# Another order for the first loads and the first units of a decoder trunk

## The diff under test

Three things are moved; the computation is the same. On SyncE's queue, token blocks 2, 3 and 4 wait for weight tiles 1 and 3 (counted from 0) and for token block 3. On GpSimd's queue, weight tiles 1 and 2 wait for both halves of the first token block, tile 3 for the second block, and the output weights for the third. In the order of steps, three units of the first block stand ahead of the second norm, and the fourth unit stands between its fourth and fifth normalization; the later norms keep their places.

```diff
@@ ffn_head, s == 0
-        for tb in range(1, NTB):
-            early = tb > 1
+        for m in first[:3]:
+            yield "up", 0, m, 0
+        for st in norm1(0, 1):
+            yield st
+        for st in n2(0, 1, 0, 4):
+            yield st
+        yield "up", 0, first[3], 0
+        for st in n2(0, 1, 4, 8):
+            yield st
+        for tb in range(2, NTB):
             yield "up", 0, first[0], tb - 1
-            if not early:
-                yield "up", 0, first[1], 0
             for c in range(4):
                 yield "sq", 0, tb, c
-            yield "up", 0, first[1 if early else 2], tb - 1
+            yield "up", 0, first[1], tb - 1
             for c in range(4):
                 yield "nm", 0, tb, c, 7
                 yield "sq", 0, tb, c + 4
             for c in range(4, KD):
                 yield "nm", 0, tb, c, 7
             yield "rt", 0, tb, 7
-            if early:
-                yield "up", 0, first[2], tb - 1
+            yield "up", 0, first[2], tb - 1
             for st in n2(0, tb):
                 yield st
             yield "up", 0, first[3], tb - 1
@@ gpsimd, win
+                        if s == 0 and m == 1:
+                            q.wait_ge(x_in[0], 0)
+                            q.wait_ge(x_in[4], 0)
+                        elif s == 0 and m == 3:
+                            q.wait_ge(x_in[1], 0)
@@ gpsimd, wout
+                    elif s == 0 and m == 0:
+                        q.wait_ge(x_in[2], 0)
@@ sync
             for tb in range(1, NTB):
-                q.wait_ge(win_in[tb if tb > 1 else 0], (0, tb if tb > 1 else 0))
+                if tb < 3:
+                    q.wait_ge(win_in[2 * tb - 1], (0, 2 * tb - 1))
+                else:
+                    q.wait_ge(x_in[2], 0)
                 q.go(e.dma_start(out=HT0[:, :, ts(tb)], in_=xT_v[:, :, ts(tb)])).then_inc(*x_in[tb].up(0))
```

## The program it belongs to

```python
def rmsnorm(x, g):
    xf = x.astype(jnp.float32)
    y = xf * lax.rsqrt(jnp.mean(xf * xf, axis=-1, keepdims=True) + EPS)
    return (y * g.astype(jnp.float32)).astype(x.dtype)

def swiglu_ffn(u, w_in, w_out):          # w_in 1024 x 5632, w_out 2816 x 1024
    gate, up = jnp.split(u @ w_in, 2, axis=-1)
    return (jax.nn.silu(gate) * up) @ w_out

for l in range(2):
    if l == 1:
        k1, k2, v = shared_kv(h, kv_norm, w_kv, cos, sin)
    h = h + 0.5 * swiglu_ffn(rmsnorm(h, ffn1_norm[l]), ffn1_w_in[l], ffn1_w_out[l])
    u = rmsnorm(h, mix_norm[l])
    h = h + (rglru_block(u, ...) if l == 0 else diff_attn_layer(u, k1, k2, v, ...))
    h = h + 0.5 * swiglu_ffn(rmsnorm(h, ffn2_norm[l]), ffn2_w_in[l], ffn2_w_out[l])
return rmsnorm(h, final_norm)
```

## Baseline

| | |
|---|---|
| time, median of 3 runs | 2880.52 us (lowest 2880.12) |
| profiled execution | 2880.96 us, span of its slowest core 2879.4 us |
| spans of the 8 cores | 2870.8 to 2879.4 us |
| PE busy | 2632.9 us, 91% of the span |
| VectorE, ScalarE, GpSimd busy | 48%, 34%, 10% |
| first 20 us | PE busy 0.00 us |
| 20 to 50 us | PE busy 2.17, 5.08 and 9.84 us in each 10 us |

### Its profile

How to read it: one execution, slowest core, us unless ns; L and a number is a source line. 1 busy time by engine, 2 the same in 40 slices (tenths; PEclk the granted TensorE clock), 3 DMA queues, 4 the chain that set the end, 5 groups by cost and what they waited for, 6 DMA issues and landing times.

```text
span 2879.4 us, 34043 instructions; the slowest of 8 cores (2870.8 to 2879.4 us)
## 1 busy us (share of the span) xinstructions
PE 2632.9 (91%) x13588; PEld 1245.8 (43%) x13832; DVE 1393.0 (48%) x2341; ACT 966.8 (34%) x1826; POOL 301.6 (10%) x580
## 2 busy tenths in 40 slices
PE   5999999787789999999999998798987889999997
PEld 1444444333334444444444444354544444444443
DVE  2524434697854324457244346545464544442346
ACT  3210014567741110141100132465755763101114
POOL 0000000143310000000000000121211310000000
PEclk9999999999899999999999999899998999999999
DMA  6331252100013321303212215211102600323113
GB/s 163 48 49 22 37 83 35 30 1 1 13 32 55 48 43 24 59 4 59 45 26 37 44 59 138 48 23 34 24 22 70 161 1 3 60 41 52 25 20 117
DMA packets 63183, 133.61 MB, mean 46 GB/s; under 512 B 7728, under 2 KB 19376, under 8 KB 62896
## 3 DMA queue, kind: packets, MB, share of 16 engines
q0 software_dynamic: 31232, 82.85, 18.0%
q1 hardware_dynamic: 31792, 48.56, 5.3%
HBM read 189.05 MB, written 16.78 MB: 71 GB/s over the span
## 4 chain that ended last, share of the span: by engine, by line
PE 77%; DVE 11%; ACT 4%; issue 3%; DMA 2%; SPq 2%; another core or an unknown queue 1%; POOL 0%; DVEq 0%; ACTq 0%
PE ps L845 76%; DVE R L1158 5%; DVE R L1161 3%; ACT R L1004 3%; SPq L1504 2%; DVE R L1154 1%; DMA R<-xT 1%; ACT L1004 1%; DMA R<-diff_w_o 1%; DVE EC L1364 1%; DVE R L1155 0%; ACT EC L1004 0%; DVE R L1338 0%; DVE R L1262 0%
## 5 line engine op out<-in xcount | busy, mean ns | idle before, releaser
L845 PE MATMUL ps<-R 128*128 128x512 bf16 (+4 forms) x13230 | 2578.2, 353 | 164.8 <-ACT R L1004 40.9
L845 PEld LDWEIGHTS ps<-R 128*128 128x128 bf16 (+1 forms) x13472 | 1215.3, 99 | 1502.2 <-issue 143.5
L1004 ACT ACTIVATE R<-ps 128x512 bf16<-128x512 f32 (+6 forms) x1149 | 569.4, 545 | 1626.4 <-PE ps L845 1587.5
L1161 DVE TENSOR_TENSOR R<-R,ps 128x512 bf16<-128x512 f32 x352 | 241.8, 687 | 919.7 <-ACT R L1004 918.8
L1158 DVE SCALAR_TENSOR_TENSOR R<-ps,R 128x512 f32<-128x512 f32 (+1 forms) x680 | 461.0, 684 | 174.7 <-PE ps L845 164.6
L1158 DVE SCALAR_TENSOR_TENSOR R<-R,EC 128x512 bf16<-128x512 f32 (+3 forms) x488 | 300.0, 664 | 49.3 <-ACT R L1004 44.7
L1004 ACT ACTIVATE R<-R 128x512 bf16<-128x512 f32 (+2 forms) x357 | 204.9, 614 | 136.1 <-DVE R L1158 78.8
L1396 POOL DMA_DIRECT2D R<-ffn_w_in x88 | 47.0, 537 | 1400.5 <-PE ps L845 1393.8
L1161 DVE TENSOR_TENSOR R<-ps,R 128x512 f32<-128x512 f32 x160 | 103.5, 685 | 135.6 <-PE ps L845 109.4
L845 PE MATMUL ps<-R,EC 128*128 128x512 bf16 (+1 forms) x230 | 85.7, 411 | 72.0 <-ACT R L1004 69.1
L1462 POOL TENSOR_TENSOR R<-R,EC 128x128 bf16<-128x128 bf16 x256 | 104.7, 425 | 433.4 <-ACT R L1004 430.4
(11 more groups left out here) (28 smaller groups left out, 201.4 us busy)
## 6 DMA issues: line engine op xcount, KB each, us to landing
R<-ffn_w_in POOLq DMA_DIRECT2D x88, 512.0 KB, 5.9
R<-ffn_w_out POOLq DMA_DIRECT2D x88, 256.0 KB, 10.0
h_spill<-R SPq DMA_DIRECT2D x4, 2048.0 KB, 12.1
R<-R SPq DMA_DIRECT2D x256, 32.0 KB, 1.9
R<-h_spill SPq DMA_DIRECT2D x4, 2048.0 KB, 19.1
R<-xT SPq DMA_DIRECT2D x3, 2048.0 KB, 26.1
outT<-R SPq DMA_DIRECT2D x6, 1024.0 KB, 4.2
R<-rg_w_in POOLq DMA_DIRECT2D x2, 2048.0 KB, 26.2
```

The lines of the kernel that those rows point to most:

```text
L845: return q.go(e.matmul(out, lhsT, rhs, start=first, stop=final, skip_group_check=shared))
L1004: return q.go(e.activation(out, in_, func, bias=bias, scale=scale))
L1161: return q.go(e.tensor_tensor(out, in0, in1, op))
```

## Measured

About level: a run takes 0.43% less time than it did.

The kernel with the change took 2868.93 us, against 2881.47 us for the kernel before in the same comparison: ratio 0.9957, 95% interval 0.9938 to 0.9977. That is 12.5 us less, with 15 forecast and 2866 us (2857 to 2875) named.

The account below looks back on a forecast made before the run. The prediction took the kernel's start to be bound by its loads: an 18.4 us lead at the first projection matmul, less 3 us lost in the second norm's hole, gives about 15 us off 2880.5, so 2866 us, range 2857 to 2875.

Parts of the forecast that it names:

- bound by its loads at the start: Kernel's start: first token block counts as landed at 31.88 us, and the first projection matmul starts 5.0 us later.
- the crowd: Loads sharing DMA engines with the first block before: four input-weight tiles, four output-weight tiles and two further token blocks.
- the two queues' mean rates: Load queues over 130 us: 304 GB/s for the tokens, 156 GB/s for the weights, which are converted on the way.
- The chain of releases: Loads behind the first block: weight tiles two and three by 22 us, block two 31, fourth tile 36.5, block three 45.5.
- The 2 us that the sum put in for each link: Estimated delay per link of the new chain of waits, added to the load times.
- The feared case: Crowded link times, 13 us per weight tile, 24 per block: block three near 90, about 2903 us; slower by over 2%: 0.01.
- the lead: First projection matmul at 18.5 us instead of 36.9, 18.4 us earlier, which has to survive the new chain of waits.
- the hole before the second norm: Second norm starts only after the third unit's SiLU, near 34.7 us; fourth unit fills part; 3 us of lead lost.
- The sum: Whole kernel: second block's first unit ends at 50 to 52 us against 66.6, gain about 15 us off 2880.5: 2866 us.

## Review

### Why the prediction was right, and which terms were off

The main cause of the 12.5 us is that the first token block now lands about 16 us earlier (31.4 to 15.5 us, means of 8 cores), because seven weight tiles and the other token blocks no longer share the DMA engines with it. The new order of units took part of that back. The two halves of the change, each built without the other:

| loads | order of units | fifth weight tile issued (the head's end), us | mean span of the 8 cores, us | executions |
|---|---|---|---|---|
| old | old | 104.9 | 2875.9 | 9 |
| new | old | 89.4 | 2859.9 | 2 |
| old | new | 108.3 | 2879.2 | 5 |
| new | new | 92.9 | 2862.8 | 4 |

At the head's end the loads bring 15.5 us and the order costs 3.4; that leaves 12.1, and the change as a whole measured 12.0. In the mean span it is 16.0 less 3.3, so just under 13, and the whole measured 13.1. The slowest core took 2865.1 us with the new loads alone.

Point by point:

- The kernel was said to be bound by its loads at the start. Right. The first projection matmul follows the landing of the first block's second half by 5.0 us before and after (31.88 to 36.87, 15.83 to 20.82). The Trainium skill, page "DMA: Bandwidth & Descriptors", section "Issuing engines are not separate DMA queues", says that transfers started by different engines run on the same 16 DMA engines and interleave. The traces agree: one weight tile from GpSimd's queue held up the first block on SyncE's by 3.0 us, and a later block takes 26.1 us to land in the crowd and 10.6 us after the change. The forecast counted two further token blocks in that crowd; the third was issued at 27.1 us, 4.8 us before the first landed.
- The first block and its weight tile were to be done near 13.5 us: a start at 3 us, 6.9 us for the block and 3.4 for the tile, by the two queues' mean rates. Off by 2 us: the second half landed at 15.1 to 15.8 us. The mis-sized term is the start, and the time from the last bytes to the squares was put at nothing; the tile and the block's own rate were about right. With the weight tile held back too, normalization began 3.0 us earlier, so the tile cost 3.0 and not 3.4. The block's bytes came from about 4.5 us on and not from 3, and nearly all of them had moved by 11 to 12 us, which is about the 6.9 us that were counted; until 4.5 us each core had moved 0.21 to 0.22 MB, and 0.18 MB of that are two tables of constants that stand ahead of the block on its queue. The squares then began at 12.5 us (mean), 0.6 to 1.3 us later.
- The chain of releases was to be in time. Right: the second block landed at 31 to 34 us (31 forecast) and was wanted at 36.3, the third at 44.3 to 49.8 (45.5 forecast). The 2 us that the sum put in for each link, an estimate without a row, were nearly right: a weight tile alone landed 5.1 us after its issue (3.4 and 2), the second block 9.9 to 10.5 (6.9 and 2). But the chain was not needed: with the first block and tile apart, and the rest released without the chain, the head ended at 92.7 us, the same. The feared case, in which each link takes as long as in the crowd, did not come near: 5 to 10 us for a weight tile, 9.9 and 10.6 for blocks two and three, 14.2 for block four beside the output weights.
- Some 3 us of the lead were to be lost in the hole before the second norm. Right in kind, slightly too small: the order alone cost 3.9 us at the second block's first SiLU and 3.4 at the head's end. Of the 3.9 us, 2.1 are waiting: in the new order the norm stands behind the third SiLU and its squares run eight in a row, so the normalizations start 7.35 us after the third SiLU instead of 5.3. Another 0.6 us is the product of the fourth unit, which stands between the two halves of the normalizations. The rest, about 1.2 us, is TensorE's clock, which the forecast put at nothing. From the first normalization to the second block's first SiLU the old order took 7.6 us on every core that kept 2.4 GHz and 8.9 to 9.0 on those that did not; the new order took 8.2 and 8.6 us on the two cores that kept it (one without the chain, one with the first weight tile held back too), and 9.4 to 10.1 on the eight cores of the change. The windows of core 0, after the change, then with the new loads and the old order:

```profile
40.00:44.00 4.00, 4.00 (x12) 1.36 (x12) 0.59 (x1) 3.92 (x6) 0.00 (x0) 0.64 0.95 363
44.00:48.00 4.00, 2.84 (x13) 1.07 (x11) 3.80 (x7) 1.27 (x2) 2.12 (x4) 1.00 0.56 165
48.00:52.00 4.00, 3.18 (x9) 1.07 (x9) 1.69 (x3) 0.00 (x0) 0.00 (x0) 0.71 1.07 309
```

```profile
40.00:44.00 4.00, 3.18 (x14) 1.07 (x11) 3.56 (x6) 2.28 (x3) 0.00 (x0) 1.00 0.87 330
44.00:48.00 4.00, 3.18 (x13) 1.19 (x13) 2.42 (x4) 0.00 (x0) 2.12 (x4) 1.00 0.43 96
48.00:52.00 4.00, 4.00 (x21) 1.76 (x18) 0.69 (x1) 3.18 (x7) 0.00 (x0) 1.00 1.07 338
```

  The first fall (0.64) comes after TensorE has run its ones matmuls at the squares' pace, the second (0.71) after it has waited for the normalizations. Core 0 is one of the five that kept their clock with the new loads and the old order. In the last 4 us ahead of the second block's first SiLU the clock fell on one core of eight in the kernel before (0.60), on three with the new loads alone (0.58 to 0.60), and on all eight both after the change and with the new order alone (0.57 to 0.63). The Trainium skill, page "TensorE: Matmul & The Clock Gate", section "What's actually happening", has the array's clock gated between two levels by how busy the engine has been. The windows fit that. The longer wait does not bring the fall every time, though: core 5 of the kernel without the chain waited as long (normalizations 7.62 us after the third SiLU) and was granted 1.00 throughout, here in the last 4 us ahead of that SiLU:

```profile
47.60:51.60 4.00, 3.18 (x13) 1.19 (x13) 1.79 (x3) 0.00 (x0) 0.00 (x0) 1.00 1.02 356
```

- The sum took the second block's first SiLU from 66.6 us to 50 to 52, so some 15 us. The 66.6 was read on one core, the slowest before, and lies 2.1 us above the mean of all eight: 1.0 us of that is there at the third SiLU already (52.45 against 51.5), and then the clock of that core fell (granted 0.80 and 0.77 from 60 to 68 us, where core 1 was granted 1.00). The means are 64.5 and 53.0, so 11.5 us. Against the 15.6 us of 66.6 to 51 that is 4.1 less: 2.1 by the core that was read, 1.6 because the second norm's squares started at 36.3 instead of 34.7 after the late landing, and 0.4 because the stretch from there to the SiLU took 16.7 us instead of 16.3.

The range held, and the mechanism that was named, the earlier landing less a hole before the second norm, is the one that the runs show. The size came out at 12.5 instead of 15 for the terms above. The largest is the reading of 66.6 us on a core that was late and had lost its clock; seven other cores of the same execution were at 63.5 to 64.8.

### What to carry to other kernels

At a start that is bound by loads, hold back everything that the first computation does not need: the new loads alone were worth 15 us here, while the chain that put the rest in turn added nothing measurable. Holding back the first weight tile as well, which the norm does not need, brought the head's end forward by another 2.5 us. Test the two halves of such a change apart: the order of units that came with the loads cost 3.4 us, and the old order fitted the new landings but for waits of 0.55 and 0.78 us on two cores. Read the step that is to be shortened on all cores, since one core of one execution can have bad luck in it.

### What the runs showed of the hardware that was not expected

One converted weight tile of 0.5 MB beside a token block of 2 MB delayed the block by 3.0 us, and in the windows from 4 to 8 us the pair moved 85 and 134 GB/s where the block alone moved 155 and 276. A large load moves its first bytes about 2 us or more after its issue: the first block is issued at 1.98 us, behind 0.18 MB of constants, and its bytes come from about 4.5; on one core of the kernel after the third block is issued at 38.9 us, when nothing else is under way, and no byte moves before 41.0. And TensorE's clock can fall after a wait of a few microseconds in the order of units: with the second norm behind a third unit, the last 4 us ahead of the second block's first SiLU were granted 0.57 to 0.63 on all eight cores, with the same loads and the old order on three of eight, and one core in another kernel went through the same wait at 1.00.
